# Attention of a split decoder block: nine products of query run and key tile per head group in place of twelve, three of them placed by a register

## The diff under test

The eight tiles are laid out per core on the host, so that each group of heads has nine units of work: tile slot 0 with the EARLY run, slots 0 to 4 with the LATE run, and slots 5 to 7 with one run each, whose number (0 or 1) TensorE and VectorE read into a register from the input. Five of the nine units keep the mask's matmul. Both runs of heads 0 to 3 are now one group and both runs of heads 4 to 7 the other; the maximum, the sum and the product of a unit go to the half of the buffer or the bank that its run names, and GpSimd copies unit 0 as the start of the EARLY maximum and sum. Parts for shift and exponential have 1, 2, 3, 1, 1 and 1 units in place of 2 each. The score banks form a ring of four. The order of the work ahead of the attention changes a little on every engine, and one warm-up matmul goes.

```diff
-GROUPS = ((0, EARLY), (0, LATE), (4, LATE), (4, EARLY))
-TILES = tuple(NT // 2 if seg == EARLY else NT for _, seg in GROUPS)
-PARTS = tuple(n // 2 for n in TILES)
-FIRST_TILE = tuple(sum(TILES[0:g]) for g in range(len(GROUPS)))
-FIRST_PART = tuple(sum(PARTS[0:g]) for g in range(len(GROUPS)))
-SCORES = tuple((g, t) for g in range(len(GROUPS)) for t in range(TILES[g]))
-MASK_FROM = 3
+SLOT = (0, 0, 1, 2, 3, 4, 5, 6, 7)
+RUN = (EARLY, LATE, LATE, LATE, LATE, LATE, None, None, None)
+NU = len(SLOT)
+FREE = RUN.index(None)
+MASKED = (0, 4, 5, 7, 8)
+UPARTS = ((0, 1), (1, 3), (3, 6), (6, 7), (7, 8), (8, 9))
+NP = len(UPARTS)
+SCORES = ((0, 0), (0, 1), (0, 2), (0, 3), (0, 4), (0, 5), (0, 6), (0, 7), (0, 8),
+          (1, 0), (1, 1), (1, 2), (1, 3), (1, 4), (1, 5), (1, 6), (1, 7), (1, 8))
+BY_DVE = tuple(n in (2, 5, 8, 11, 14, 17) for n in range(len(SCORES)))
...
     def dve_mask(dve):
 
-        for seg, tiles in ((EARLY, slice(0, NT // 2)), (LATE, slice(MASK_FROM, NT))):
-            n, queries = tiles.stop - tiles.start, slice(SEG * seg, SEG * seg + SEG)
-            i = dve.tensor_tensor(mask[:, tiles, queries], posq[:, queries].unsqueeze(1).to_broadcast([P, n, SEG]),
-                                  posk[:, tiles].unsqueeze(2).to_broadcast([P, n, SEG]), ALU.is_lt)
+        for tiles, runs in ((slice(0, 1), slice(EARLY, EARLY + 1)), (slice(3, 5), slice(LATE, LATE + 1)), (slice(6, 8), slice(0, 2))):
+            n, queries = tiles.stop - tiles.start, slice(SEG * runs.start, SEG * runs.stop)
+            nq = queries.stop - queries.start
+            i = dve.tensor_tensor(mask[:, tiles, queries], posq[:, queries].unsqueeze(1).to_broadcast([P, n, nq]),
+                                  posk[:, tiles].unsqueeze(2).to_broadcast([P, n, nq]), ALU.is_lt)
         i.then_inc(mask_done, 1)
 
...
         pe.wait_ge(ones_wide_done, 1)
-        for i in range(20):
+        for i in range(19):
             pe.matmul(bank(0), ones_r[:, :], ct_hi[:, 0:BANK], start=True, stop=True)
...
-    SEQ = ["A0", "Z0", "Z1", "Z2", "Z3", "R0", "R1", "S0", "N0", "S1", "N1", "N2", "N3", "K0", "K1", "N4", "K2", "K3", "N5", "N6", "N7"]
+    SEQ = ["A0", "Z0", "Z1", "Z2", "Z3", "R0", "R1", "N0", "S0", "S1", "N1", "N2", "N3", "K0", "K1", "K2", "K3", "N4", "N5", "N6", "N7"]
...
+    def free_runs(e):
+
+        e.wait_ge(pos_in, 16)
+        at = NT + NQ
+        return [e.value_load(pos_i[0:1, at + f:at + f + 1], min_val=0, max_val=1) for f in range(NU - FREE)]
+
+    def unit_at(u, step, runs):
+
+        return step * RUN[u] if u < FREE else runs[u - FREE] * step
...
-    def pe_scores(pe, g, t):
-        n = FIRST_TILE[g] + t
+    def pe_scores(pe, g, u, runs):
+        n, t = SCORES.index((g, u)), SLOT[u]
         if n == 0:
...
-            pe.wait_ge(kn_squared, NT)
         before = [i for i in range(n) if S_BANK[i] == S_BANK[n]]
         if before:
-            wait_score(pe, before[-1])
+            wait_score(pe, *SCORES[before[-1]])
+        elif S_BANK[n] < 6:
+            pe_after_heads(pe, S_BANK[n])
+        at = unit_at(u, SEG, runs)
         dst, keys = by_head(bank(S_BANK[n])[:, 0:W]), slice(P * t, P * t + P)
-        masked = GROUPS[g][1] == EARLY or t >= MASK_FROM
-        pe.matmul(dst, ct_hi[:, keys], group_cols(qa_hi, g), start=True, stop=False)
-        pe.matmul(dst, ct_hi[:, keys], group_cols(qa_lo, g), start=False, stop=False)
-        pe.matmul(dst, ct_lo[:, keys], group_cols(qa_hi, g), start=False, stop=False)
-        pe.matmul(dst, krt[:, keys], group_cols(qr_hi, g), start=False, stop=False)
-        last = pe.matmul(dst, krt[:, keys], group_cols(qr_lo, g), start=False, stop=not masked)
-        if masked:
-            far = mask[:, t, SEG * GROUPS[g][1]:SEG * GROUPS[g][1] + SEG].unsqueeze(1).to_broadcast([P, GH, SEG])
+        pe.matmul(dst, ct_hi[:, keys], group_cols(qa_hi, g, at), start=True, stop=False)
+        pe.matmul(dst, ct_hi[:, keys], group_cols(qa_lo, g, at), start=False, stop=False)
+        pe.matmul(dst, ct_lo[:, keys], group_cols(qa_hi, g, at), start=False, stop=False)
+        pe.matmul(dst, krt[:, keys], group_cols(qr_hi, g, at), start=False, stop=False)
+        last = pe.matmul(dst, krt[:, keys], group_cols(qr_lo, g, at), start=False, stop=u not in MASKED)
+        if u in MASKED:
+            far = mask[:, t, bass.ds(at, SEG)].unsqueeze(1).to_broadcast([P, GH, SEG])
             last = pe.matmul(dst, far_b[:, :], far, start=False, stop=True)
         last.then_inc(s_done, 1)
 
...
-    def dve_running_max(dve, g, t):
-        wait_scores(dve, FIRST_TILE[g] + t + 1)
...
-        if t > 1:
-            dve.wait_ge(max_done, FIRST_TILE[g] - g + t - 1)
-        dve.tensor_tensor(sofar, scores[g % 2][:, 0, :] if t == 1 else sofar, now, ALU.max).then_inc(max_done, 1)
-
...
+    def pool_start_max(pool, g):
+
+        wait_score(pool, g, 0)
+        pool.tensor_copy(running_max[g][:, 0:W], scores[g][:, 0, :]).then_inc(max_started, 1)
+
+    def dve_running_max(dve, g, u, runs):
+
+        wait_score(dve, g, u)
+        at = unit_at(u, W, runs)
+        sofar, now = running_max[g][:, bass.ds(at, W)], scores[g][:, u, :]
+        if u == 2:
+            wait_score(dve, g, 1)
+        else:
+            dve.wait_ge(max_done[g], u - 2)
+        if u >= FREE:
+            dve.wait_ge(max_started, g + 1)
+        dve.tensor_tensor(sofar, scores[g][:, 1, :] if u == 2 else sofar, now, ALU.max).then_inc(max_done[g], 1)
...
-    def dve_shift(dve, g, part):
-        dve.wait_ge(m_spread, g + 1)
-        s = part_of(scores[g % 2], part)
-        m = bank(M_BANK)[:, 0:W].unsqueeze(1).to_broadcast([P, 2, W])
+    def dve_shift(dve, g, part, runs):
+        a, b = UPARTS[part]
+        dve.wait_ge(m_spread, 2 * g + 1 + (a > 0))
+        s = scores[g][:, a:b, :]
+        m = psum[:, bass.ds(unit_at(a, BANK, runs) + M_BANK * BANK, W)].unsqueeze(1).to_broadcast([P, b - a, W])
         dve.tensor_tensor(s, s, m, ALU.subtract).then_inc(shifted, 1)
...
+    def pool_start_sum(pool, g):
+
+        pool.wait_ge(exp_done, NP * g + 1)
+        pool.tensor_copy(key_sum[g][:, 0:W], scores[g][:, 0, :]).then_inc(sum_started, 1)
...
+    def pe_values(pe, g, part, runs):
+
         if part == 0:
-            wait(pe, t_copied, g - 1)
             if g == 0:
-                wait_scores(pe, FIRST_TILE[1])
-            if g == 1:
...
+                pe_after_heads(pe, T_BANK)
+            else:
+                pe.wait_ge(t_copied, 2)
+        pe.wait_ge(exp_done, NP * g + part + 1)
+        a, b = UPARTS[part]
+        for u in range(a, b):
+            dst = psum[:, bass.ds(unit_at(u, BANK, runs) + T_BANK * BANK, W)]
+            last = pe.matmul(dst, c[:, SLOT[u], :], scores[g][:, u, :], start=u < 2, stop=True,
+                             skip_group_check=True)
         last.then_inc(pv_done, 1)
...
+            pe_scores(pe, 0, 0, runs)
...
+            pe_scores(pe, 0, 8, runs)
+            pe_scores(pe, 1, 0, runs)
+            pe_scores(pe, 1, 1, runs)
+            pe_scores(pe, 1, 2, runs)
+            pe_scores(pe, 1, 3, runs)
+            pe_turn_max(pe, 0, EARLY)
+            pe_scores(pe, 1, 4, runs)
+            pe_turn_max(pe, 0, LATE)
+            pe_spread_max(pe, 0, EARLY)
+            pe_scores(pe, 1, 5, runs)
+            pe_spread_max(pe, 0, LATE)
+            pe_scores(pe, 1, 6, runs)
+            pe_scores(pe, 1, 7, runs)
+            pe_scores(pe, 1, 8, runs)
+            pe_values(pe, 0, 0, runs)
+            pe_values(pe, 0, 1, runs)
+            pe_values(pe, 0, 2, runs)
+            pe_values(pe, 0, 3, runs)
+            pe_values(pe, 0, 4, runs)
+            pe_values(pe, 0, 5, runs)
+            pe_turn_max(pe, 1, EARLY)
+            pe_turn_max(pe, 1, LATE)
+            pe_spread_max(pe, 1, EARLY)
+            pe_spread_max(pe, 1, LATE)
+            pe_turn_sums(pe, 0, EARLY)
+            pe_turn_sums(pe, 0, LATE)
+            pe_values(pe, 1, 0, runs)
+            pe_spread_sums(pe, 0, EARLY)
+            pe_values(pe, 1, 1, runs)
+            pe_spread_sums(pe, 0, LATE)
+            pe_values(pe, 1, 2, runs)
             pe_outputs(pe, 0)
+            pe_values(pe, 1, 3, runs)
+            pe_values(pe, 1, 4, runs)
             pe_pair(pe, STAGES[0], 0, 0, 4)
+            pe_values(pe, 1, 5, runs)
+            pe_turn_sums(pe, 1, EARLY)
+            pe_turn_sums(pe, 1, LATE)
+            pe_spread_sums(pe, 1, EARLY)
             pe_pair(pe, STAGES[0], 0, 4, 8)
+            pe_spread_sums(pe, 1, LATE)
             pe_pair(pe, STAGES[0], 1, 0, 4)
             pe_outputs(pe, 1)
...
+def key_tiles(core):
+
+    j = core // 2
+    return [0, 1, 2, 6 - j, 7 - j] + list(range(3, 6 - j)) + list(range(1, j + 1))
+
+
+def tile_runs(core):
+
+    j = core // 2
+    return np.array([LATE] * (3 - j) + [EARLY] * j, np.int32)
 
...
```

(263 more changed lines are left out.)

277 lines of the change are left out of this document (75 added, 202 removed).

## The computation

```python
q = rms_norm((c_q @ w_uq).reshape(b, s, 8, 192), g_qnorm)       # then rope on the last 64
k = rms_norm(concat([k_nope, k_pe]), g_knorm)                   # then rope on the last 64
def attend(q_blk, pos_blk):
    sc = einsum('bqhd,bkhd->bhqk', q_blk, k) * scale
    mask = pos_blk[:, None, :, None] >= positions[:, None, None, :]
    sc = where(mask, sc, finfo.min)
    p = softmax(sc, axis=-1)
    return einsum('bhqk,bkhd->bqhd', p, v)
x = x + attend(...).reshape(b, s, 1024) @ w_o
```

## Baseline

| what | value |
|---|---|
| median of 3 timed runs | 410.28 us (409.52, 410.28, 442.41) |
| the profiled execution's own time | 388.28 us |
| its span on the slowest core | 386.4 us (the cores: 384.7 to 386.5 us) |
| mean granted TensorE clock, by core | 0.995 to 0.999 |
| TensorE busy | 377.5 us, 98% |
| VectorE busy | 202.9 us, 53% |
| ScalarE busy | 176.4 us, 46% |
| GpSimd busy | 16.2 us, 4% |
| DMA | 99.44 MB, mean 257 GB/s |
| chain of waits that ended last | TensorE 94%, DMA 2% |

### Profiler output for the unedited kernel

One profiled execution on the slowest core, in us unless ns is written; L12 is line 12 of the kernel. 1 busy time (PEld: TensorE's weight loads), 2 busy tenths in 40 slices (PEclk: granted clock), 3 DMA queues, 4 the chain that ended last, 5 costly groups with the idle time before them and its releaser, 6 DMA issues.

```text
span 386.4 us, 6793 instructions; the slowest of 8 cores (384.7 to 386.5 us)
## 1 busy us (share of the span) xinstructions
PE 377.5 (98%) x2752; PEld 351.9 (91%) x2752; DVE 202.9 (53%) x376; ACT 176.4 (46%) x370; POOL 16.2 (4%) x32
## 2 busy tenths in 40 slices
PE   6999998999999999999999999999999999999996
PEld 5899986899999999999999999999997888888884
DVE  2875979999424011110001105443368899899883
ACT  3777868986333011010101101000058999987770
POOL 1271300000000000000000000000000000000000
PEclk9999989999999999999999999999999999999999
DMA  7999999100099999989899899989899999999301
GB/s 149 330 311 324 333 332 343 50 1 2 0 271 312 327 303 309 280 294 294 292 281 318 285 275 304 295 271 308 289 287 303 327 338 341 339 335 348 140 2 54
DMA packets 15151, 99.44 MB, mean 257 GB/s; under 512 B 1680, under 2 KB 1936, under 8 KB 3856
## 3 DMA queue, kind: packets, MB, share of 16 engines
q1 hardware_dynamic: 15120, 99.01, 79.6%
HBM read 98.47 MB, written 0.52 MB: 256 GB/s over the span
## 4 chain that ended last, share of the span: by engine, by line
PE 94%; DMA 2%; ACT 1%; issue 1%; SPq 0%; DVE 0%; DVEq 0%
PE psum L309 52%; PE psum L1389 8%; PE psum L1387 8%; PE psum L1391 8%; PE psum L416 5%; PE psum L1056 3%; DMA raw<-in_w_latent 2%; PE psum L786 1%; PE psum L787 1%; PE psum L788 1%; PE psum L1437 1%; PE psum L944 1%; PE psum L945 1%; PE psum L946 1%; PE psum L948 1%; PE psum L947 1%
## 5 line engine op out<-in xcount | busy, mean ns | idle before, releaser
L1382 DVE TENSOR_TENSOR w_lo<-raw,w_hi 128x1024 fp32r<-128x1024 f32 x64 | 76.5, 1222 | 8.2 <-ACT w_hi L1378 4.9
L309 PE MATMUL psum<-act_b,raw 128*128 128x132 f32 (+1 forms) x640 | 72.4, 276 | 0.0
L309 PEld LDWEIGHTS psum<-act_b,raw 128*128 128x128 f32 x640 | 72.1, 190 | 0.0
L1378 ACT ACTIVATE w_hi<-raw 128x1024 fp32r<-128x1024 f32 x64 | 65.8, 1053 | 7.5 <-PE psum L1391 7.5
L309 PE MATMUL psum<-act_a,raw 128*128 128x132 f32 x512 | 58.7, 276 | 0.0
L309 PEld LDWEIGHTS psum<-act_a,raw 128*128 128x128 f32 x512 | 58.1, 190 | 0.1
L309 PE MATMUL psum<-m,raw 128*128 128x132 f32 x512 | 57.8, 276 | 0.0
L309 PEld LDWEIGHTS psum<-m,raw 128*128 128x128 f32 x512 | 57.7, 190 | 0.0
L1238 DVE TENSOR_TENSOR xres<-psum,xres 128x264 f32<-128x264 f32 x8 | 3.5, 433 | 58.1 <-PE psum L309 58.1
L1300 DVE SCALAR_TENSOR_TENSOR total<-psum,r_n 128x264 f32<-128x264 f32 x16 | 6.9, 433 | 44.9 <-PE psum L309 44.8
L1306 ACT ACTIVATE m<-total 128x264 f32<-128x264 f32 x16 | 6.8, 423 | 47.5 <-DVE total L1300 47.5
(11 more groups left out here) (237 smaller groups left out, 519.8 us busy)
## 6 DMA issues: line engine op xcount, KB each, us to landing
raw<-in_stream SPq DMA_DIRECT2D x88, 1024.0 KB, 7.2
xt<-in_xt SPq DMA_DIRECT2D x7, 512.0 KB, 9.2
raw<-in_w_latent SPq DMA_DIRECT2D x2, 384.0 KB, 7.4
xres<-in_xq SPq DMA_DIRECT2D x1, 528.0 KB, 11.5
xt<-in_xt SPq DMA_DIRECT2D x2, 256.0 KB, 7.8
raw<-in_w_uk SPq DMA_DIRECT2D x1, 512.0 KB, 8.2
out<-x_tok SPq DMA_DIRECT2D x2, 256.0 KB, 2.1
cols<-in_cols SPq DMA_DIRECT2D x1, 80.5 KB, 2.5
```

The lines of the kernel that those rows point to most:

```text
L309: return pe.matmul(dst, raw[:, slot, tile * P:tile * P + P], moving, start=start, stop=stop)
L1378: act.activation(w_hi[:, q % SPLIT, :], raw_piece(q), ACT.Copy).then_inc(w_hi_done, 1)
L1382: dve.tensor_tensor(w_lo[:, q % SPLIT, :], raw_piece(q), f32(w_hi[:, q % SPLIT, :]), ALU.subtract).then_inc(w_lo_done, 1)
```

## Measured

Slower: a run takes 4.2% more time than it did.

The changed kernel took 404.53 us in the median of 10 timed executions (403.28 to 406.14); the kernel before, in the same rounds, 409.92 us (388.17 to 442.41). The comparison's ratio is 1.0419, 95% interval 1.0329 to 1.0508, with the verdict unclear. That ratio cannot be understood without one fact: it sets executions of the changed kernel at 403 to 406 us against those of the kernel before at about 388 us, and what differs between the two kinds is the granted clock of some cores.

A forecast was written before the change was run, and what follows sets the result against it. TensorE was taken to bound the attention: 14.7 us removed, less 2 to 3 us of new idle time and under 1 us for registers, plus a few tenths, net about 12 us (3.1%), giving 397.0 us, range 392 to 403 us.

The forecast's parts named there:

- scaled by proportion: Whole kernel: net about 12 us of the profiled 386.5 us span, 3.1%, carried to timed runs as 410.28 x 0.968 = 397 us.
- TensorE bounds the attention, and the later stages just start earlier: Attention: TensorE busy 14.71 and 14.96 of 15 us; DMA moves nothing there, its weight ring stays full, so later stages advance.
- Six meetings at 2.06 us and eight masks at 0.286 us, 14.7 us: Attention: five-matmul meetings at 1.52 us plus 0.54 us latent products; 12.4 us and 2.3 us of masks leave TensorE.
- New waits of 2 to 3 us at the second group's maximum: Attention: four staggered chains become two, little work stands behind the second's maximum, so TensorE idles 2 to 3 us more.
- The reordered start is worth a few tenths: Ahead of the attention: the reordered start and one warm-up matmul less together save a few tenths of a us.

## Looking back

### Why the prediction was wrong

The prediction said 397 us, 392 to 403 us, faster by over 2% with a chance of 0.84. The median was 404.53 us against 409.92 us, and the comparison's ratio 1.042; on cores with the same clock the change is worth 1.2% at full clock (mean clock of the core over 0.97; 385.25 to 380.7 us) and 1.6% at the lowered one (0.92; 408.0 to 401.4 us). The direction on like cores was right, the size was about half or less.

The main cause of the 1.042 is the clock, not the change. In most executions of either kernel one or more pairs of cores run at 0.81 of the full clock for about 160 us, and since the time is that of the slowest core, one such pair sets it: 410 against 388 us before, 404 against 383.7 us changed. The 388 us executions of before were set against the 404 us ones of the changed kernel. That the change doesn't bring the lower clock was shown by running both kernels in the same rounds: 40 of 68 pairs lowered before, 6 of 20 changed. The prediction had seen that the timed runs took 410 us where the profiled one took 388, and scaled by proportion without looking at the clock of the single cores, so it had neither this cause nor room for it. The clock is not what put the time above 403 us, though: the medians of 409.92 and 404.53 us are both of executions with lowered pairs, and they lie 5.4 us apart where 13 us were forecast. The main cause of that is the price of the removed work: 14.7 us in the forecast, 7.3 us in the traces.

Step by step:

- *TensorE bounds the attention, and the later stages just start earlier*: right. The work behind the attention took 115.6 and 115.5 us between the same two points.
- *Six meetings at 2.06 us and eight masks at 0.286 us, 14.7 us*: this is the step that failed. The lengths of matmuls overlap, and were added: 24 meetings at 1.52 us would be 36.5 us, and in the trace of before they started within 24.1 us (63.8 to 87.9 us), with other work between. The distance between starts is 0.13 us where the length is 0.29 us; the whole of the removed work is 7.3 us. With that work put back on TensorE alone, full cores went from 380.7 to 384.55 us (4.75 us at equal clock, 2 us more hidden in waits), and with a second portion of it to 391.0 us, 7.5 us further at equal clock, not 14.7 us.
- *New waits of 2 to 3 us at the second group's maximum*: nearly right in size, and half of it by luck. TensorE's waits in the attention went from 1.4 to 3.5 us with the new order ahead of it, and to 3.1 us with the old one; only 1.2 us of it is the second group's running maximum and its reduction, the rest lies at the first scores, where the prediction had put nothing.
- *What was not in the sum*: with TensorE less dense (6.78 of 8 us busy), the clock fell to 0.5 for 3.4 us right behind, at 88 us, on all four full cores of the first profile, which costs 1.7 us. It did so on 15 of the 20 full cores profiled with the changed attention, on none of the six with the removed work put back, and not on three whose TensorE was busy the same 6.78 of 8 us; so the density is a likely cause and not a shown one. The kernel before had such a stretch on six of its eight profiled cores too, but near 50 us, and no core had it twice; 22 of the 70 full cores of the changed kernel did, by their mean clock of 0.991.
- *The reordered start is worth a few tenths*: nothing. With the old order and 20 warm-up matmuls the full cores took 380.55 us, with the new order 380.7 us.

So 7.3 us removed and 1.7 us back in waits are 5.6 us, and 5.6 us is what cores without a stretch at 0.5 gained (mean clock 0.999 or 1.000; 384.3 us, 24 cores, to 378.75 us, 14 cores). The close match is in part luck: with the removed work put back these cores took 383.5 us, 0.8 us less than before the change, though TensorE waited as little as before (1.5 against 1.4 us). No run shows what this 0.8 us is. Over all full cores, with the short stretches at 0.5, the gain was 4.6 us.

The Trainium skill's page "Perfetto Trace Analysis", section "Identifying the Most-Contended Engine", says that the busy share of matmuls is not a good measure of how close TensorE is to its roofline, because its instructions are pipelined. The trace agrees that they are: 0.29 us long, 0.13 us apart.

The Trainium skill's page "TensorE: Matmul & The Clock Gate", section "Seeing it yourself", tells of a peak-current limiter that grants 13/16 of the clock, 1.95 GHz, to a whole die once three of its cores run dense matmuls, and holds it while the load lasts. The level agrees with the 0.81 of the rows. The rest differs here: pairs of cores fell, in one profile cores 0, 1, 4 and 5, and the clock came back after 160 us with TensorE as busy as before; the measurement decides.

### What to carry to other kernels

Price work on TensorE by the distance from one start to the next in the timeline; if the busy times of an engine's groups add up to more than the stretch they lie in, they are not a price. Where an all-core kernel's timed runs and its profiled one differ, look at the span and clock of every core first, and compare cores of the same level: here 22 us of the clock hid 5 us of a change. Cutting work from the bounding engine makes the waits between its pieces count, and 7.3 us less work was 5.6 us less time, on cores of one clock level.

### What the runs showed of the hardware

- Granted clock in pairs: cores 0/1, 2/3, 4/5 and 6/7 were at the same level in every one of the 64 executions kept here, while other pairs of the same die were at the other level. Between 21% of pairs (5 of 24, with two warm-up matmuls) and all of them (20 of 20, the kernel before in the last rounds) were lowered, by kernel and occasion.
- The stretch at 0.81 lasted 159 to 163 us in each of the 22 profiled cores that had it, although the matmuls went on; in core 0 of the changed kernel it began between 12 and 16 us. It made a core of either kernel 21 to 23 us slower (401.4 against 380.7 us, 408.0 against 385.25 us). It did not get longer with more work in it: two portions of added work left it at 161 to 163 us.
- A matmul of rounded fp32 (float32r) with 264 columns starts 0.125 us after the one before at full clock (65.14, 65.27, 65.40 us); an fp32 one takes 0.23 us for each of its two records (4.17 us for 18), and 0.21 us lies between the first two starts of a meeting that follows a bf16 mask matmul, which itself starts 0.04 us ahead of it.
